# First block's attention in pairs of heads, values summed by key block over two query blocks

### What is the reference?

```python
q = (rmsnorm(q_lat, q_norm_g) @ w_uq).reshape(B, S, 8, 128 + 64)     # S = 512, rank 512
q_nope, q_rope = q[..., :128], q[..., 128:]
kv = (rmsnorm(kv_lat, kv_norm_g) @ w_ukv).reshape(B, S, 8, 128 + 128)  # rank 256
k_nope, v = kv[..., :128], kv[..., 128:]
q_rope, k_rope = apply_rope(q_rope, cos, sin), apply_rope(k_rope, cos, sin)
# per query block of 128
s = (q_nope @ k_nope.T + q_rope @ k_rope.T) * (128 + 64) ** -0.5
p = softmax(where(causal, s, -inf))
y_mla = (p @ v) * silu(g_mla)
# then, for the whole layer
out = concat([y_mla, y_pool, y_conv]) @ w_out + b_out
```

### What was edited?

Two heads share three weight units (rotary queries of both with the query of the first; keys and values of both; the query of the second). The rotary projection is made once for a pair on 128 rows, and its rotation is made of a product by cosines on VectorE, four ScalarE copies that swap the halves, and a product and a sum on GpSimd. The values of a pair are projected two token blocks at a time for both heads (256 columns). The transposed probabilities of two query blocks lie side by side, so that the product with the values of a key block has 256 columns where both query blocks see it. The softmax scale goes into the query copies, and the maximum is negated as it is read. The mix's low parts are written in place, and the order of the mix tiles and the banks of the scores differ. The second block keeps its form.

```diff
-MIX_ORDER = [0, 1, 2, 3, 4, 5, 6, 8, 9, 10, 11, 12, 13, 14, 15, 7]
+MIX_ORDER = [0, 1, 2, 3, 4, 5, 12, 13, 8, 9, 10, 11, 6, 14, 15, 7]
...
-HEAD_COLS = (512, 768)
+HEAD_COLS = (1024, 1024, 512)
...
-BANKS_1 = (5, 4, 6, 7)
+BANKS_1 = (5, 4, 3, 5)
...
-        QR = at("q_rope", [P, NT], F32R, OFF_A + 4 * KB)
+        QR = [at("q_rope0", [P, NT], F32R, OFF_A + 4 * KB), at("q_rope1", [P, NT], F32R, OFF_A + 13 * KB)]
+        SIN2 = at("sin_rows", [P, NT], F32, OFF_A + 15 * KB)
+        COS2 = at("cos_rows", [P, NT], F32, OFF_A + 17 * KB)
+        RS = at("rope_swap", [P, NT], F32, OFF_XH + 14 * KB)
+        VPH = [at(f"v_pair_hi{b}", [P, QB, 2 * VDIM], F32R, OFF_XL + 8 * b * KB) for b in range(2)]
+        VPL = [at(f"v_pair_lo{b}", [P, QB, 2 * VDIM], F32R, OFF_XL + (8 * b + 4) * KB) for b in range(2)]
...
+                def rope_sum(p):
+                    pp = HEAD_PAIRS * l + p
+                    pool.wait_ge(S["rope_sw"], 4 * (pp + 1))
+                    nc.gpsimd.tensor_tensor(out=RS[:, :], in0=RS[:, :], in1=SIN2[:, :], op=ALU.mult)\
+                        .then_inc(S["rope_sum"], 1)
+                    pool.wait_ge(S["rope_sum"], 2 * pp + 1)
+                    nc.gpsimd.tensor_tensor(out=TR[:, :], in0=TR[:, :], in1=RS[:, :], op=ALU.add)\
+                        .then_inc(S["rope_sum"], 1)
+                rope_sum(0)
                 for h in range(HEADS):
...
+                    hh = HEADS * l + h
+                    softmax_norm(hh, (0, 1))
+                    if h % 2 and h < HEADS - 1:
+                        rope_sum(h // 2 + 1)
+                    softmax_norm(hh, (2, 3))
...
+                def swaps(p, n):
+                    pp = HEAD_PAIRS * l + p
+                    act.wait_ge(S["rope_cos"], pp + 1)
+                    for to, at_row in ((0, 32), (32, 0), (64, 96), (96, 64))[2 * n:2 * n + 2]:
+                        nc.scalar.activation(RS[to:to + 32, :], PS[1][at_row:at_row + 32, :], ACT.Copy)\
+                            .then_inc(S["rope_sw"], 1)
+                act.wait_ge(S["krl"], 2 * (l + 1))
+                swaps(0, 0)
+                swaps(0, 1)
                 for h in range(HEADS):
...
+                    hh, p, b = HEADS * l + h, h // 2, h % 2
+                    act.wait_ge(S["k_mm"], hh + 1)
                     act.wait_ge(S["s_mm"], QB * hh)
...
+                    nc.scalar.activation(XH[:, 15, :], PS[1 if h else 2][:, :], ACT.Copy).then_inc(S["kn_hi"], 1)
                     if h:
...
+                        pt_hi1(hh - 1, 0)
+                    if b == 0:
+                        act.wait_ge(S["rope_sum"], 2 * (HEAD_PAIRS * l + p + 1))
+                        for n in range(2):
+                            r = slice(ROPE * n, ROPE * (n + 1))
+                            nc.scalar.activation(QR[n][r, :], TR[r, :], ACT.Copy, scale=MLA_SCALE)\
+                                .then_inc(S["qr_hi"], 1)
+                    if h >= 2:
+                        to_mix(l, h - 2)
+                    act.wait_ge(w_used, pair_unit(l, p, 2 * b))
+                    nc.scalar.activation(QNH[:, :], PS[0][:, :], ACT.Copy, scale=MLA_SCALE).then_inc(S["qn_hi"], 1)
+                    if b == 0:
+                        head_split(l, PAIR_UNITS * (p + 1))
+                    else:
+                        head_split(l, PAIR_UNITS * (p + 1) + 1)
+                        if p + 1 < HEAD_PAIRS:
+                            swaps(p + 1, 0)
+                    if b:
+                        act.wait_ge(w_used, pair_unit(l, p, 1))
+                    else:
+                        act.wait_ge(S["v_mm"], HEAD_PAIRS * l + p + 1)
+                    act.wait_ge(S["pv_mm"], max(2 * (HEADS * l + 2 * p - 2), 0))
+                    nc.scalar.activation(VPH[p % 2][:, 2 * b:2 * b + 2, :],
+                                         PS[3][:, :].rearrange("p (t d) -> p t d", t=2), ACT.Copy)\
+                        .then_inc(S["v_hi"], 1)
                     if h:
...
+                        pt_hi1(hh - 1, 1)
+                        pt_hi1(hh - 1, 2)
+                    if b and p + 1 < HEAD_PAIRS:
+                        swaps(p + 1, 1)
+                    softmax_exp(hh, 0, 1.0, BANKS_1)
+                    softmax_exp(hh, 1, 1.0, BANKS_1)
+                    if b:
+                        head_split(l, PAIR_UNITS * (p + 1) + 2)
+                    softmax_exp(hh, 2, 1.0, BANKS_1)
+                    if h == HEADS - 1:
+                        to_mix(l, 6)
+                        to_mix(l, 7)
+                    softmax_exp(hh, 3, 1.0, BANKS_1)
...
+            def pt_hi1(hh, t):
+                act.wait_ge(S["p_tr"], QB * hh + (2, 4, 4)[t])
+                act.wait_ge(S["pv_mm"], 2 * hh + (0, 0, 1)[t])
+                n, bank = (3 * P, NT, 3 * P)[t], (6, 7, 6)[t]
+                nc.scalar.activation(PTH[t % 2][:, :n], PS[bank][:, :n], ACT.Copy).then_inc(S["pt_hi"], 1)
...
+                def rope_cos(p):
+                    pp = HEAD_PAIRS * l + p
+                    dve.wait_ge(S["rope_mm"], pp + 1)
+                    dve.wait_ge(S["tables"], 6 * (l + 1))
+                    TT(out=TR[:, :], in0=PS[1][:, :], in1=COS2[:, :], op=ALU.mult).then_inc(S["rope_cos"], 1)
+                dve.wait_ge(S["rope_k"], 4 * l + 4)
+                rope_cos(0)
                 for h in range(HEADS):
...
+                    hh, p, b = HEADS * l + h, h // 2, h % 2
                     dve.wait_ge(S["kn_hi"], hh + 1)
...
+                    TT(out=XL[:, 15, :], in0=PS[1 if h else 2][:, :], in1=XH[:, 15, :].bitcast(F32),
+                       op=ALU.subtract).then_inc(S["kn_lo"], 1)
                     if h:
...
+                        pt_lo1(hh - 1, 0)
+                    if b == 0:
+                        for n in range(2):
+                            r, other = slice(ROPE * n, ROPE * (n + 1)), slice(ROPE * (1 - n), ROPE * (2 - n))
+                            dve.wait_ge(S["qr_hi"], 2 * (HEAD_PAIRS * l + p) + n + 1)
+                            STT(out=QR[n][other, :], in0=TR[r, :], scalar=MLA_SCALE, in1=QR[n][r, :].bitcast(F32),
+                                op0=ALU.mult, op1=ALU.subtract).then_inc(S["qr_lo"], 1)
+                    if h >= 2:
+                        to_mix(l, h - 2)
+                    dve.wait_ge(S["qn_hi"], hh + 1)
+                    STT(out=QNL[:, :], in0=PS[0][:, :], scalar=MLA_SCALE, in1=QNH[:, :].bitcast(F32),
+                        op0=ALU.mult, op1=ALU.subtract).then_inc(S["qn_lo"], 1)
+                    if b == 0:
+                        head_split(l, PAIR_UNITS * (p + 1))
+                    else:
+                        head_split(l, PAIR_UNITS * (p + 1) + 1)
+                        if p + 1 < HEAD_PAIRS:
+                            rope_cos(p + 1)
+                    dve.wait_ge(S["v_hi"], hh + 1)
+                    TT(out=VPL[p % 2][:, 2 * b:2 * b + 2, :], in0=PS[3][:, :].rearrange("p (t d) -> p t d", t=2),
+                       in1=VPH[p % 2][:, 2 * b:2 * b + 2, :].bitcast(F32), op=ALU.subtract).then_inc(S["v_lo"], 1)
                     if h:
...
+                        pt_lo1(hh - 1, 1)
+                        pt_lo1(hh - 1, 2)
+                    neg_max(hh, 0, BANKS_1)
+                    neg_max(hh, 1, BANKS_1)
+                    recip(hh, 0)
+                    if b:
+                        head_split(l, PAIR_UNITS * (p + 1) + 2)
+                    neg_max(hh, 2, BANKS_1)
+                    recip(hh, 1)
                     if h:
                         head_out(hh - 1, h - 1)
...
+                    recip(hh, 2)
+                    if h == HEADS - 1:
+                        to_mix(l, 6)
+                        to_mix(l, 7)
+                    neg_max(hh, 3, BANKS_1)
+                    recip(hh, 3)
...
-                V.reduce_max(ST[:, i:i + 1], PS[banks[i]][:, :P * (i + 1)], axis=AXX).then_inc(S["s_max"], 1)
-                dve.wait_ge(S["s_max"], QB * hh + i + 1)
-                TS(ST[:, 4 + i:5 + i], ST[:, i:i + 1], -scale, None, ALU.mult).then_inc(S["s_nb"], 1)
+                V.reduce_max(ST[:, 4 + i:5 + i], PS[banks[i]][:, :P * (i + 1)], axis=AXX, negate=True)\
+                    .then_inc(S["s_nb"], 1)
...
-                TT(out=XL[:, k, :], in0=G[:, k, :], in1=XH[:, k, :].bitcast(F32), op=ALU.subtract)\
+                TT(out=MLO[:, k, :], in0=G[:, k, :], in1=XH[:, k, :].bitcast(F32), op=ALU.subtract)\
...
+                def project(out, u, cols, k0, kt):
+                    slot, before, _ = unit(l, POS_HEAD + u)
+                    pe.wait_ge(w_lo, before + 1)
+                    for k in range(kt):
+                        if u < PAIR_UNITS:
+                            pe.wait_ge(S["lat_lo"], 6 * l + k0 + k - 7)
+                        c = cols + k * P
+                        last = products(out, WH[:, slot, c:c + P], WL[:, slot, c:c + P],
+                                        XH[:, k0 + k, :], XL[:, k0 + k, :], k == 0, k == kt - 1)
```

(168 more changed lines are left out.)

197 lines of the change are left out of this document (31 added, 166 removed).

### Where does the old version spend its time?

One profiled execution on the slowest core, in us unless ns is written; L12 is line 12 of the kernel. 1 busy time (PEld: TensorE's weight loads), 2 busy tenths in 40 slices (PEclk: granted clock), 3 DMA queues, 4 the chain that ended last, 5 costly groups with the idle time before them and its releaser, 6 DMA issues.

```text
span 2587.9 us, 32248 instructions
## 1 busy us (share of the span) xinstructions
PE 2474.0 (96%) x11864; PEld 2007.4 (78%) x11864; DVE 1315.6 (51%) x1923; ACT 877.8 (34%) x1332; POOL 383.8 (15%) x379
## 2 busy tenths in 40 slices
PE   5899999999998999999999999799999999999997
PEld 2678888788887778888788787488877888887886
DVE  8555543377544655444377544825236444444333
ACT  4422222344322622222244322522223444444221
POOL 6300000022000600000022000403001211212000
PEclk8999999999999999999999999899999999999998
DMA  3355554211232355554211322233331222222432
GB/s 136 118 180 167 174 185 136 91 51 66 82 97 75 125 172 165 183 187 138 81 66 66 114 95 76 69 127 98 97 94 61 74 81 81 75 79 73 153 96 76
DMA packets 79436, 281.94 MB, mean 109 GB/s; under 512 B 8960, under 2 KB 9216, under 8 KB 78976
## 3 DMA queue, kind: packets, MB, share of 16 engines
q1 hardware_dynamic: 62496, 217.49, 25.5%
q0 software_dynamic: 16864, 63.45, 7.3%
HBM read 272.51 MB, written 8.39 MB: 109 GB/s over the span
## 4 chain that ended last, share of the span: by engine, by line
PE 78%; issue 15%; DVE 5%; POOL 1%; ACT 1%; DMA 0%; DVEq 0%; SPq 0%; POOLq 0%; ACTq 0%
PE bank L278 24%; PE bank L280 24%; PE bank L279 24%; PE bank L1669 1%; DVE x_lo L916 1%; POOL sum L363 1%; DVE w_lo L273 1%; PE bank L1630 1%; PE bank L1731 0%; DVE sum L929 0%; PE bank L1632 0%; PE bank L1633 0%; PE bank L1631 0%; PE bank L1634 0%; DVE x_res L1432 0%
## 5 line engine op out<-in xcount | busy, mean ns | idle before, releaser
L278 PE MATMUL bank<-x_lo,w_hi 128*128 128x512 f32 (+1 forms) x2960 | 1183.0, 400 | 40.5 <-DVE x_lo L916 21.5
L280 PE MATMUL bank<-x_hi,w_hi 128*128 128x512 f32 (+1 forms) x2960 | 1160.1, 392 | 0.0
L279 PE MATMUL bank<-x_hi,w_lo 128*128 128x512 f32 (+1 forms) x2960 | 1158.7, 391 | 0.0
L273 DVE TENSOR_TENSOR w_lo<-w_raw,w_hi 128x1024 fp32r<-128x1024 f32 (+2 forms) x398 | 493.0, 1243 | 843.5 <-ACT w_hi L263 841.2
L263 ACT ACTIVATE w_hi<-w_raw 128x1024 fp32r<-128x1024 f32 (+2 forms) x398 | 407.5, 1030 | 1009.5 <-PE bank L280 993.8
L278 PEld LDWEIGHTS bank<-x_lo,w_hi 128*128 128x128 f32 (+1 forms) x2960 | 554.3, 187 | 169.7 <-issue 40.2
L280 PEld LDWEIGHTS bank<-x_hi,w_hi 128*128 128x128 f32 (+1 forms) x2960 | 552.2, 187 | 125.6
L279 PEld LDWEIGHTS bank<-x_hi,w_lo 128*128 128x128 f32 (+1 forms) x2960 | 553.8, 187 | 116.6 <-issue 2.4
L350 POOL TENSOR_SCALAR probs<-probs,stats 128x128 f32<-128x128 f32 (+3 forms) x128 | 138.0, 1084 | 745.6 <-DVE stats L1163 745.6
L356 POOL DMA_DIRECT2D ada_w<-wada x96 | 51.2, 533 | 574.5 <-DVE ada_w L812 574.5
L622 ACT ACTIVATE probs<-bank,stats 128x128 f32<-128x128 f32 (+3 forms) x128 | 67.5, 528 | 155.4 <-DVE stats L1177 100.7
(11 more groups left out here) (279 smaller groups left out, 2228.4 us busy)
## 6 DMA issues: line engine op xcount, KB each, us to landing
w_raw<-stream SPq DMA_DIRECT2D x398, 512.0 KB, 3.5
ada_w<-wada POOLq DMA_DIRECT2D x96, 512.0 KB, 4.7
x_res<-xT SPq DMA_DIRECT2D x16, 256.0 KB, 5.4
x_res_spill<-x_res POOLq DMA_DIRECT2D x8, 512.0 KB, 6.7
x_res<-x_res_spill POOLq DMA_DIRECT2D x8, 512.0 KB, 7.0
outT<-x_res SPq DMA_DIRECT2D x16, 256.0 KB, 2.3
cond_b<-cond POOLq DMA_DIRECT2D x2, 1024.0 KB, 5.1
row_params<-rows POOLq DMA_DIRECT2D x1, 1536.0 KB, 8.3
```

The lines of the kernel that those rows point to most:

```text
L273: nc.vector.tensor_tensor(out=WL[:, slot, :cols[n]], in0=RAW[:, slot, :cols[n]], in1=WH[:, slot, :cols[n]].bitcast(F32), op=ALU.subtract). ...
L278: nc.tensor.matmul(out, wh, xl, start=first, stop=False)
L279: nc.tensor.matmul(out, wl, xh, start=False, stop=False)
L280: return nc.tensor.matmul(out, wh, xh, start=False, stop=last)
```

### What were the times without the change?

| what | value |
|---|---|
| median of 3 runs | 2590.47 us (2589.67 to 2591.71) |
| profiled execution, its own time | 2589.56 us |
| its span in the profile, granted clock | 2587.9 us, 0.98 |
| TensorE busy over the span | 2474.0 us (96%) |
| VectorE, ScalarE, GpSimd busy over the span | 1315.6, 877.8, 383.8 us |
| in 557 to 573 us (one head of layer 0): TensorE | 15.81 of 16 us, granted clock 1.00 |
| same stretch: VectorE, ScalarE, GpSimd | 12.23, 7.01, 2.79 us |
| weight units moved | 398 of 512 KB |

### What was expected?

TensorE's issue of matmuls was taken to set the pace in the first block's attention stage. The sum was 2590 - 60 of TensorE work + 16 of waits = 2546 us, range 2531 to 2563.

### Faster or slower?

Run time stayed within half a per cent, down by 0.26%.

| | before | after |
|---|---|---|
| median | 2590.26 us (2589.26 to 2592.05, 11 runs) | 2583.64 us (2582.12 to 2585.30, 11 runs) |
| ratio to before, 95% interval | | 0.9974 (0.9966 to 0.9982) |
| span of the profiled execution, granted clock | 2587.9 us, 0.980 | 2581.8 us, 0.970 |
| TensorE instructions, busy | 11864, 2474.0 us | 11384, 2433.2 us |
| weight units moved | 398 | 390 |

The account below looks back on a forecast made before the run.

Parts of the forecast that it names:

- about 60 us of TensorE work out: Attention stage, first block's two layers: rotary projections 22 us, value projection 19 us, summing values 19 us, gross about 60 us.
- 16 us of waits in: Attention stage: 8 us of waits at the layer starts and 8 us in the odd heads come back.
- that TensorE's matmuls set the pace: Attention stage, 16 heads: TensorE busy 15.81 of 16 us, VectorE 12.23, ScalarE 7.01, GpSimd 2.79.
- what a matmul of 256 columns costs: TensorE: neighbouring matmuls start 0.12 us apart at 256 columns, 0.11 at 128, so twice the columns cost almost nothing more.
- the two value products: Each head: value projection 2.64 to 1.44 us, summing values by key block 3.30 to 2.10 us; 19 us each in all.
- The shared rotary projection: Attention heads: sharing takes 6 matmuls of 512 columns from each of 16 heads at 0.23 us, 22 us.
- about 16: Attention stage of the first block's two layers: 16 heads of about 16 us each.
- The way to a slower kernel: Every head waits over 4 us for GpSimd's rotary sum and late probabilities: 72 us, 2602 us; slower by over 0.2%: 0.05.
- the start of a layer: Before a layer's first scores: rotary sum some 8 us against about 5 of projections, query copy queued; 4 us per layer, 8.
- The step that failed: Odd heads: swaps, two weight splits and value split queue ahead of the third score block; 1 us per pair, 8 us.

### Why was the prediction wrong: the gain was there, the waits were mis-sized?

The forecast was 2546 us (2531 to 2563): about 60 us of TensorE work out, 16 us of waits in. Measured were 2583.64 us against 2590.26. The work did go out; 32 us of waits came in, and 23 us of TensorE's time at half clock behind them. The granted clock is given as a share of full speed.

**Main cause.** In the odd head of each pair ScalarE's copy of the second query waited for a count that only the shared value projection completes. The query's last matmul ended at 560.33 us, the copy began at 564.88. The value copy stands behind it in the same queue, its bank is needed by the third block of scores, and TensorE stood idle for 3.08 us in six odd heads; behind each of these waits its granted clock was at 0.50, of the two levels the 1.2 GHz one, for 3.4 to 5.6 us of dense work. With the query copy and the value copy each waiting for its own count and nothing else altered the kernel took 2549.26 us: these two constants held 34.4 us.

**Right: that TensorE's matmuls set the pace, and what a matmul of 256 columns costs.** The forecast read 0.12 us for 256 columns and 0.11 for 128 from the start times, and took 19 us for each of the two value products. With both put back into 128 columns on top of the early query copy the kernel rose from 2549.26 to 2582.26 us, 33.0 us, and 6.4 us of waits were hidden by the longer heads: about 39 us in all. The shared rotary projection was not undone alone, so its 22 us are not shown by a run of their own. Two measurements agree with them: a head without rotary projection takes 12.99 us where a head took 18.02, 5.0 less, of which 2.4 are the value products' by the forecast and 2.6 stay for the 12 rotary matmuls; and with the three waits shortened together the kernel took 2537.82 us, 52.4 us under the one before. A head of the kernel before takes these 18 us and not the "about 16" of the forecast, which no term of its sum uses. The way to a slower kernel that it priced at 72 us, over 4 us of wait in every head for GpSimd's rotary sum and late probabilities, did not come: TensorE waited 0.5 us a layer for GpSimd's probabilities, and 4.5 in each layer's first head for the rotary sum and the query copy behind it.

**Right in kind: the start of a layer.** Four more us of wait per layer were forecast because the rotary sum runs through ScalarE's swaps and GpSimd. The wait ahead of the first scores went from 1.46 to 4.54 us, 3.1 more. The GpSimd passes took 1.28 and 1.26 us and not 1.6.

**The step that failed: "In every odd head the swaps, two weight splits and the value split stand in one queue ahead of the third score block; I put 1 us per pair, 8 us."** The place was right, the size was not: 3.08 us of wait, and 0.35 ahead of the first scores for the query's low part, in each of the first three pairs of a layer; 0.50 and 0.35 in the last, which has no swaps. That is 22 us and not 8, before the clock. Of the two weight splits one stands ahead of the value split on ScalarE and on VectorE, the other behind it. The forecast counted the queue and let the query copy start when the query was done; it started 4.55 us later. The counter of used weight units counts completions in their order, and that order is first query, second query, values; the constant in the wait was that of the third. The Trainium skill, in "TensorE: Matmul & The Clock Gate", section "Architectural detail", says that ScalarE's queue is strictly first in, first out; the trace agrees: ScalarE sat idle for 6.11 us ahead of that copy, while the weight split behind it, whose data had landed at 554.59 us, was not taken up. That both parts of the chain matter was shown by moving only the swaps behind the value copy, with the late start kept: the wait fell from 3.08 to 1.10 us and the time to 2563.74 us.

**Left out: the clock behind a wait.** No term stood for it. Before the change the attention stage ran at 1.00 throughout; after it 11.3 us of TensorE time in the first layer and 11.6 in the second went to low clock. With the six waits filled by 13 useless matmuls each, which take as long as the wait did, the clock stayed at 1.00 there and the kernel ran in 2576.29 us, 7.3 us faster than without them. Behind the filled waits its matmuls gain 12.8 us, and 5.5 of these are given back, 4.5 of them where the transposes now wait for GpSimd, whose two rotary passes stand ahead of the probabilities. The 34.4 us of the main cause are then 6 x (3.08 + 0.35) and 2 x 0.85 of waits and 12.8 of clock, less 1.9 us more of waits for GpSimd's probabilities: 33.2, with some 1 us left over. The same page of the Trainium skill, in "What's actually happening", has the array throttled by default and released by activity; the rows agree, 1.00 before the wait, 0.50 behind it and 1.00 again behind the dense work. By that rule idle time on the bounding engine is dearer than its length, which is the term that was missing.

**Left out: the end of a layer.** The forecast had nothing for the hand-over to the output projection. There the copy and split of the last head's transposed probabilities stood behind the last exponential, a weight split and two mix tiles, and TensorE waited 4.56 us where it had waited 1.12 and 1.06. Handing them over earlier took the changed kernel to 2573.39 us, 10.3 us less, clock included.

**The account.** The forecast missed by 37.6 us. Waits came to 32 us where it had 16, and low clock to 23 us where it had nothing: 39 us, so these two cover the miss. The two repairs bring 44.7 us, and with an earlier query copy in a layer's first head the three together took the kernel to 2537.82 us, 45.8 less than 2583.64 and 8 us under the forecast.

### What carries over to other kernels?

Where TensorE bounds a stage, price a shortened stage by walking the queue that feeds it, with the wait that each instruction really has: for a shared counter, write down the order in which it is counted up and which completion each constant stands for. The slack that hid a late copy goes with the work that is removed, so look for what becomes exposed at every boundary (first head, odd head, last head). Read the granted clock behind each wait, and price the dense work that runs at half of it (here 1.6 to 2.5 us behind a wait of 3.1); then ask which engine the slow clock had been hiding. And where neighbours start 0.11 us apart at 128 columns and 0.12 at 256, widen the product: 384 narrow matmuls put back cost 33.0 us.

### What did the runs show of the hardware that was not expected?

- At each of six waits of 3.08 us the granted clock fell from 1.00 to 0.50, in four during the wait and in two 0.4 and 0.6 us after its end, and 3.4 to 5.6 us of dense matmuls then ran at it: their starts lie 0.32 us apart at 384 columns where they lie 0.17 to 0.18 apart at full clock.
- Work that is thrown away made the kernel faster: 78 matmuls of 512 columns in the place of six waits took 7.3 us off the time.
- The waits of the kernel before, none above 1.6 us in the attention stage, left the granted clock at 1.00, and so did those of 1.10 us in the odd heads when only the swaps had been moved.
